# Wider score and value matmuls, constant matmuls between stages, and tile-by-tile ends in a two-layer decoder

**Profile.** How to read it: one execution, slowest core, us unless ns; L and a number is a source line. 1 busy time by engine, 2 the same in 40 slices (tenths; PEclk the granted TensorE clock), 3 DMA queues, 4 the chain that set the end, 5 groups by cost and what they waited for, 6 DMA issues and landing times.

```text
span 1734.5 us, 20865 instructions
## 1 busy us (share of the span) xinstructions
PE 1611.7 (93%) x7928; PEld 1374.8 (79%) x7928; DVE 1228.0 (71%) x1060; ACT 1009.2 (58%) x978; POOL 45.9 (3%) x77
## 2 busy tenths in 40 slices
PE   6999789999969899579999999999999999999993
PEld 6889678888859898458888888888888888888882
DVE  4755444444446554548888888888888888888884
ACT  4444344334333452247777777777777777777772
POOL 0010000000010000100000000000000000000001
PEclk9995789999989965779999999999999999999997
DMA  9673255555544110169999999999999999999992
GB/s 302 219 241 123 85 194 188 184 186 194 179 134 141 49 50 1 63 242 381 372 366 394 377 380 393 373 380 391 362 388 376 378 395 370 385 388 373 372 364 86
DMA packets 208358, 469.10 MB, mean 270 GB/s; under 512 B 11440, under 2 KB 34672, under 8 KB 208112
## 3 DMA queue, kind: packets, MB, share of 16 engines
q1 hardware_dynamic: 204192, 446.56, 71.4%
q0 software_dynamic: 1536, 16.78, 2.7%
q10 hardware_dynamic: 2576, 5.05, 0.8%
HBM read 461.02 MB, written 19.92 MB: 277 GB/s over the span
## 4 chain that ended last, share of the span: by engine, by line
PE 90%; DVE 5%; ACT 2%; DMA 1%; issue 1%; POOL 1%; ACTq 0%; POOLq 0%; DVEq 0%
PE ps L993 30%; PE ps L1000 15%; PE ps L1033 15%; PE ps L1041 7%; PE ps L689 3%; PE ps L690 3%; PE ps L691 3%; PE ps L1019 2%; PE ps L932 2%; PE ps L897 2%; PE ps L930 1%; PE ps L910 1%; PE ps L931 1%; PE ps L781 1%; DVE w_lo L1491 1%
## 5 line engine op out<-in xcount | busy, mean ns | idle before, releaser
L1491 DVE TENSOR_TENSOR w_lo<-raw,w_hi 128x2048 fp32r<-128x2048 f32 x410 | 936.0, 2288 | 274.9 <-ACT w_hi L1167 273.9
L1167 ACT ACTIVATE w_hi<-raw 128x2048 fp32r<-128x2048 f32 x410 | 783.5, 1915 | 363.0 <-PE ps L1000 228.2
L993 PE MATMUL ps<-w_hi,hg_hi 128*128 128x512 f32 x896 | 356.8, 398 | 1.4 <-DVE hg_lo L1934 1.4
L993 PE MATMUL ps<-w_hi,hg_lo 128*128 128x512 f32 x896 | 351.6, 392 | 0.0
L1000 PE MATMUL ps<-w_lo,hg_hi 128*128 128x512 f32 x896 | 241.2, 392 | 0.0
L993 PEld LDWEIGHTS ps<-w_hi,hg_hi 128*128 128x128 f32 x896 | 169.6, 189 | 35.9 <-DVE hg_lo L1934 1.8
L1000 PEld LDWEIGHTS ps<-w_lo,hg_hi 128*128 128x128 f32 x896 | 169.4, 189 | 35.8
L993 PEld LDWEIGHTS ps<-w_hi,hg_lo 128*128 128x128 f32 x896 | 169.9, 190 | 33.6
L1033 PE MATMUL ps<-w_hi,act_hi 128*128 128x512 f32 x576 | 178.4, 391 | 4.2 <-DVE act_lo L1831 4.2
L1033 PE MATMUL ps<-w_hi,act_lo 128*128 128x512 f32 x576 | 177.6, 390 | 0.0
L1041 PE MATMUL ps<-w_lo,act_hi 128*128 128x512 f32 x576 | 151.7, 390 | 0.0
(11 more groups left out here) (265 smaller groups left out, 1869.0 us busy)
## 6 DMA issues: line engine op xcount, KB each, us to landing
raw<-in_moe_w_gate_dram SPq DMA_DIRECT2D x112, 1024.0 KB, 7.4
raw<-in_moe_w_up_dram SPq DMA_DIRECT2D x112, 1024.0 KB, 7.1
raw<-in_moe_w_down_dram SPq DMA_DIRECT2D x112, 1024.0 KB, 7.3
raw<-in_w_in_dram SPq DMA_DIRECT2D x16, 1024.0 KB, 6.8
raw<-in_ffn_w_gate_dram SPq DMA_DIRECT2D x16, 1024.0 KB, 5.1
raw<-in_ffn_w_up_dram SPq DMA_DIRECT2D x16, 1024.0 KB, 5.1
raw<-in_ffn_w_down_dram SPq DMA_DIRECT2D x16, 1024.0 KB, 5.0
raw<-in_w_o_dram SPq DMA_DIRECT2D x8, 1024.0 KB, 6.7
```

Source lines behind the costliest of these rows:

```text
L993: pe.matmul(ps[:, bank + t, :], lhs(k, t)[i], hi, start=k == 0 and i == 0, stop=False, skip_group_check=True)
L1167: act.activation(w_hi[:, n % SPLITS, 0:words], raw[:, n % RING, 0:words], ACT.Copy).then_inc(hi_ready.sem, 1)
L1491: dve.tensor_tensor(w_lo[:, n % SPLITS, 0:words], raw[:, n % RING, 0:words], w_hi[:, n % SPLITS, 0:words].bitcast(F32), ALU.subtract).then ...
```

**Timings so far.**

| quantity | before |
|---|---|
| median of the timed runs | 1734.69 us |
| time of the profiled execution | 1736.35 us |
| its span | 1734.5 us |
| mean granted clock of TensorE | 0.929 |
| busy: TensorE matmuls, VectorE, ScalarE | 93%, 71%, 58% |
| share of the chain that ended last: TensorE, VectorE | 90%, 5% |
| granted clock, 110 to 120 us (attention of layer 0, early) | 1.00 |
| granted clock, 130 to 180 us (attention of layer 0, late) | 0.50 |
| granted clock, 600 to 620 us (attention of layer 1, early) | 1.00 |
| granted clock, 630 to 680 us (attention of layer 1, late) | 0.50 |
| granted clock, 800 to 1680 us (experts) | 1.00 |

**Computes.**

```python
for l in range(DEPTH):                       # DEPTH = 2
    h = _rmsnorm(x, g_pre_mix[l])
    m = _hybrid_mixer(h, ...)                # projection, three groups of heads, output projection
    x = x + _rmsnorm(m, g_post_mix[l])
    h = _rmsnorm(x, g_pre_ffn[l])
    if l % 2 == 0:
        f = _swiglu(h, ...)                  # dense, 4096 wide
    else:
        f = _moe(h, ...)                     # 8 experts of 3584, the top 2 of each token
    x = x + _rmsnorm(f, g_post_ffn[l])

# the attention of each head, in blocks of 128 queries
s = einsum(q, k) * scale - slope * dist      # masked where the key is ahead or out of the window
p = softmax(s)
o = einsum(p, v)
```

**Change tried.**

- Scores: the part for the near keys of groups A and C streams 256 columns where it streamed 128 (the second 128 land in unused columns of the same bank); the diagonal matmul comes last instead of first, and the sum is begun by the first matmul.
- Values: the high by low matmul streams both halves of the operand (128 columns) where it streamed one (64).
- `keep_clock`: matmuls of the identity with constants, 384 columns each, into a bank that is free: 6 ahead of the transposes of a stage in three places, 19 after the routing.
- Output projection and dense layer: the last piece does all of tile 0 ahead of tile 1, with a semaphore between, and the squares of the norm after it wait for their own tile.
- The last gathering has one semaphore for each tile; `rest_mixed(layer, 0)` goes ahead of `group_out(5)` on VectorE.

```diff
@@ pool @@
-                                    ).then_inc(y_back.sem, 16)
+                                    ).then_inc(y_back[t].sem, 16)
@@ scores @@
-                    pe.matmul(ps[:, j % 2, 0:SPAN], diag[:, halvings, :], spans[:, span, :], start=True, stop=False,
-                              skip_group_check=True)
-                    for dst, q0, n in ((ps[:, j % 2, 0:P], 0, P), (ps[:, j % 2, P:SPAN], P, S)):
+                    near = ps[:, j % 2, 0:P] if kind == "B" else view(ps, j % 2 * 512, [[SPAN, 2], [1, P]])
+                    for dst, q0, n in ((near, 0, P if kind == "B" else S), (ps[:, j % 2, P:SPAN], P, S)):
                         for i, (q, k) in enumerate(pairs):
-                            last = pe.matmul(dst, q[:, q0:q0 + P], k[:, 0:n], start=False, stop=(i == len(pairs) - 1),
-                                             skip_group_check=True)
+                            pe.matmul(dst, q[:, q0:q0 + P], k[:, 0:n] if n == P or q0 else k.rearrange("p (a n) -> p a n", a=2),
+                                      start=(q0 == 0 and i == 0), stop=False, skip_group_check=True)
+                    last = pe.matmul(ps[:, j % 2, 0:SPAN], diag[:, halvings, :], spans[:, span, :], start=False, stop=True,
+                                     skip_group_check=True)
@@ values @@
-                            pe.matmul(own, lhs[0], v[:, 1, :], start=False, stop=False, skip_group_check=True)
+                            pe.matmul(view(ps, (bank + t) * 512 + col + 256, [[-256, 2], [1, HEAD]]), lhs[0], v,
+                                      start=False, stop=False, skip_group_check=True)
@@ output_projection @@
-                    for kk in range(HALF_F):
+                    end = i == KD // HALF_F - 1
+                    order = [(kk, t) for kk in range(HALF_F) for t in range(NT)]
+                    for kk, t in sorted(order, key=lambda o: o[1]) if end else order:
...
+                        if end and (kk, t) == (HALF_F - 1, 0):
+                            last.then_inc(near_done.sem, 1)
@@ down, second half of the dense layer's last chunk @@
+                        for t in range(NT):
+                            for ff in range(HALF_F):
...
+                            if t == 0:
+                                last.then_inc(near_done.sem, 1)
@@ tensor @@
+            def keep_clock(count, bank):
+
+                for i in range(count):
+                    pe.matmul(ps[:, bank, 0:384], ident, con[:, 0:384], start=True, stop=True)
...
             for layer in range(DEPTH):
+                if layer:
+                    keep_clock(6, 0)
                 turn_h(2 * layer)
                 project(layer)
                 attention(layer)
                 output_projection(layer)
+                keep_clock(6, 4)
                 turn_h(2 * layer + 1)
                 if layer % 2 == 0:
                     dense()
                 else:
                     route()
+                    keep_clock(19, 4)
                     pe.wait_ge(over_ready.sem, 1)
                     moe_pass(0)
@@ scalar, post_norm @@
+                    elif t == 0:
+
+                        act.wait_ge(near_done.sem, b + 1)
+                    else:
+                        wait_piece(act, piece_used, (MIXER_AT[b // 2] + N_MIXER, DENSE_AT + 6 * DCH)[b % 2] - 1, 0)
@@ vector @@
+                rest_mixed(layer, 0)
                 group_out(5)
-                rest_mixed(layer, 0)
...
-                dve.wait_ge(y_back.sem, 16 * 2 * NT)
+                dve.wait_ge(y_back[t].sem, 16 * 2)
```

More of the change, by code:

```diff
@@ L383, in decoder_kernel @@
         mix_ready = stage("mix_ready", 4)
+        near_done = stage("near_done", 1)
         silu_ready = stage("silu_ready", 0)
@@ L411, in decoder_kernel @@
         y_whole = stage("y_whole", 0)
-        y_back = stage("y_back", 0)
+        y_back = [stage(f"y_back{t}", 0) for t in range(NT)]
         dve_chain = stage("dve_chain", 0)
@@ L927, in values @@
                             lhs = pt_hi[:, j % 2, at:at + P], pt_lo[:, j % 2, at:at + P]
-                            own = ps[:, bank + t, col:col + HEAD]
                             wide = view(ps, (bank + t) * 512 + col, [[256, 2], [1, HEAD]])
                             pe.matmul(wide, lhs[0], v, start=(i == 0), stop=False, skip_group_check=True)
-                            pe.matmul(own, lhs[0], v[:, 1, :], start=False, stop=False, skip_group_check=True)
+                            pe.matmul(view(ps, (bank + t) * 512 + col + 256, [[-256, 2], [1, HEAD]]), lhs[0], v,
+                                      start=False, stop=False, skip_group_check=True)
                             last = pe.matmul(wide, lhs[1], v, start=False, stop=(i == t), skip_group_check=True)
@@ L974, in output_projection @@
                     wait_piece(pe, lo_ready, n, 0)
-                    for kk in range(HALF_F):
+                    end = i == KD // HALF_F - 1
+                    order = [(kk, t) for kk in range(HALF_F) for t in range(NT)]
+                    for kk, t in sorted(order, key=lambda o: o[1]) if end else order:
                         k = HALF_F * i + kk
[L977 to L981, removed]
+                        lhs = [m[part][:, k % 4, t * P:(t + 1) * P] for m in (mix_hi, mix_lo)]
+                        for half in range(2):
+                            last = passes(ps[:, 2 * t + half, :], lhs,
+                                          piece_view(n, kk * D + half * 512, [[1, 512]]), k == 0, k == KD - 1)
+                        if end and (kk, t) == (HALF_F - 1, 0):
+                            last.then_inc(near_done.sem, 1)
                     last.then_inc(piece_used.sem, 1)
@@ L1025, in down @@
                 for half in range(2):
+                    if last_one and tiles == NT and half:
+                        wait_piece(pe, lo_ready, n + half, r)
+                        for t in range(NT):
+                            for ff in range(HALF_F):
+                                f = HALF_F * half + ff
+                                lhs = act_hi[:, t, f * P:(f + 1) * P], act_lo[:, t, f * P:(f + 1) * P]
+                                for c2 in range(2):
+                                    last = passes(ps[:, 4 + 2 * t + c2, :], lhs,
+                                                  piece_view(n + half, ff * D + c2 * 512, [[1, 512]]),
+                                                  False, f == FCH // P - 1)
+                            if t == 0:
+                                last.then_inc(near_done.sem, 1)
+                        last.then_inc(piece_used.sem, 1)
+                        continue
                     wait_piece(pe, hi_ready, n + half, r)
@@ L1344, in mixer @@
                     split(w_o_at + i, 0)
-                wait_piece(act, piece_used, w_o_at + 3, 0)
                 act.wait_ge(mixed_ready.sem, mixed_ready.at(layer, 2))
@@ L1395, in _ @@
                     split_w_in(1, 0, 1)
-                    wait_piece(act, piece_used, DENSE_AT + 6 * DCH - 1, 0)
                     post_norm(1, lambda t: ps[:, 4 + 2 * t:6 + 2 * t, :])
```

**Effect.** The edit saved 3.4% of the run time.

The changed kernel took 1673.93 us (median of ten runs, 1672.21 to 1678.0) against 1736.09 us (median of ten, 1713.07 to 1738.96): a ratio of 0.9658, 95% interval 0.9628 to 0.9689. Nine of the ten times of before lie at 1734.69 to 1738.96 us, one at 1713.07 us; the times after have no such second group.

The account below looks back on a forecast made before the run. TensorE was taken to set the end, at half clock where most of the change acts. Terms 43 + 7 + 4 + 3 - 3 = 54 us gave 1681 us, and 1684 with a late switch allowed for; range 1667 to 1722.

Parts of the forecast that it names:

- The clock in the attention: Sliding-window heads in both attentions: extra columns bring the clock back, 30 heads fall from 3.73 to about 2.3 us, 43 us.
- near the switch: Attention clock before the change: one of three times lay 21.6 us under the median, about one layer's heads at full clock.
- The price of the columns: Wider score and value matmuls: at one column a cycle, some 18 heads already at full clock lose 3 us.
- The order ahead of the output projection: Ahead of the output projection, behind the attention: the new order saves 2 us.
- Norm gaps: TensorE's waits for three norms: tile 0 finishing half a piece ahead takes some 2.3 us off each, 7 us.
- The last gathering by tile: At the end of the kernel: gathering by tile saves 2 us.
- Constant matmuls: Sixes fit in the wait at an estimated 3.7 us, the nineteen only just in 14.0 us; all give back perhaps 3 us.
- the feared 10 us of overrun: After the routing: the nineteen constant matmuls at half clock overrun by 10 us, part of the slow case of 1749 us.
- the late switch in one layer: In one layer, the clock switches late; an allowance made between the sum, 1681 us, and the forecast, 1684 us.

Follow-up runs that it names:

- the burst: Kernel before, matmuls still narrow, with six constant matmuls of 384 columns ahead of the scores of job 16 in each layer; 1708.04 us, ratio 0.9876.

**Why the prediction was right, and where its terms were off.**

The forecast was 1684 us, from a sum of 1681, with a range of 1667 to 1722; 1673.93 us were measured. The direction and the main cause held; several of the smaller terms did not. The single terms, with stretches of the profiled executions:

**The clock in the attention: forecast 43 us, measured 43 us. This is the main cause.** Before, TensorE dropped from 2.4 to 1.2 GHz ahead of the values of the ninth head in both layers and took 3.73 us a head to the end. With the value matmul alone widened, or the score matmuls alone, each attention took 63.6 us instead of 85.0, 21.4 us less in each layer; with the values widened the last eleven heads came 2.29 us apart on the mean, waits included, where 2.3 had been forecast. With the rest of the change and narrow matmuls, both profiled attentions took 81.4 us. The forecast called the kernel near the switch, from one time in three that was 21.6 us lower; the runs bear this out, as such times came up again (1714.55 to 1720.72 us) and the difference is one layer's 21.4 us.

What the forecast did not know is how the switch works. It took the columns as what *brings the clock back*. In the heads they kept it from falling: they carry it over two waits of 0.6 and 0.96 us that stand as before. Two runs with narrow matmuls show what those heads lack. With the two weight splits moved out of the attention, and so without these waits, the clock stayed at 1.00 through all score sums and fell only near the end. With six constant matmuls put into the middle, heads at 3.73 us went to 1.97 us and stayed there. That wide matmuls can also raise a fallen clock stands in one trace, of the changed kernel without constants: it fell at 627.0 us, among the last values of layer 1, and was back at 630.4 us, behind eight transposes and wide value matmuls alone. What is not settled is why one execution of a narrow kernel keeps its clock over the two waits and another does not: it did so in layer 0 of the profiled execution with the burst, ahead of the burst.

The Trainium skill, page "TensorE: Matmul & The Clock Gate", section "What's actually happening", has half rate as the default and activity as what releases it; the trace of the burst agrees, 0.50 ahead of it and 1.00 behind it. The Trainium skill, on the same page, section "A second HAM failure mode: psum-queue depth-cycling", has short idle times between groups of matmuls as one way in which the clock is lost and comes back again and again. The trace agrees with the loss, behind waits of 0.96 and 0.86 us; with narrow heads the clock did not come back.

**The price of the columns: forecast 3 us lost at full clock, measured none.** This step failed. It priced a column at one cycle. At full clock a head took 1.97 us narrow and 1.98 us wide, though it streams 448 columns more (a head of group C). In the timelines a group of three value matmuls takes 0.33 to 0.36 us from its start to the next group's in both kernels, with 64 or with 128 columns in the middle one: something other than the columns paces them, and the extra ones fill time that passed anyway. What paces them, the weight loads for one, was not isolated.

**The order ahead of the output projection: forecast 2 us, measured 5.4.** A term too small. With wide matmuls in the old order an attention took 63.6 us, in the changed kernel 60.9: 2.7 us in each layer, where the split of the first mixed rows no longer waits for VectorE to scale the last group: TensorE's wait for it went from 3.35 to 0.62 us.

**Output projections: not in the sum, measured 4.7 us.** They started at 0.50 before and now start at 1.00: 25.6 and 25.5 us became 23.2 each. The wide matmuls alone do not do this. With the values or the scores alone widened the attention ended at full clock, but the clock fell in or right behind the wait of 3.35 us ahead of the projection, and the projections took 24.4 to 25.2 us. The new order with narrow matmuls, the attention being at half clock, gave 24.0 and 24.1 us. It takes both: the clock kept in the heads, and the short wait. So the new order, forecast at 2 us, was worth more than the 5.4 us above.

**Norm gaps: forecast 7 us, measured 7.5.** Each of the three gaps shrank by 2.3 to 2.6 us: tile 0 is half a piece ahead, as forecast. **The last gathering by tile: forecast 2 us, measured 2.2.**

**Constant matmuls: forecast 3 us.** A gain of this size is not shown. The stages around them gained 2.2 us in all (dense 1.4, experts 2.5, projection and routing -1.7), but without constants the kernel took 1676.09 us, which the intervals do not tell from the full change, and its experts took 956.4 us against 956.0 us with them. Six took 4.0 us, where 3.7 had been forecast from 2.00 us for four of 256 columns; scaled by columns that time gives 4.5. The nineteen after the routing overran their wait by half a microsecond only: the clock came up while they ran, so that the feared 10 us of overrun did not come. The six ahead of the dense layer let it begin at full clock. In the gap between the layers six did not help: the projection behind them started at half clock, its matmuls 0.21 us apart, with and without them. Ahead of the routing they did harm: the router's matmuls ran at half clock, and without constants at full clock.

The terms missed, 3 + 3.4 + 4.7 us, make up the 11 us by which the span of the profiled executions shrank more than the 54 forecast: 65.0 us. The medians are 62.2 us apart. All three misses went the same way, so the range, and not the sum, held the result; the late switch in one layer, for which 3 us more had been allowed, was not seen.

**What to carry to other kernels.**

Read the granted clock by stretch before anything else: an engine at 0.50 shows as fully busy, and the largest term here, 43 of 65 us, was in a stretch where TensorE was busy all the time. Find the first wait behind which the clock is gone. It can be cured at either end, by moving the work that causes the wait or by streaming more columns in matmuls that are paced by something else; each was worth 40 to 44 us here by the medians. Cures of one fall do not add up: widening the values or the scores was each enough, and widening both gave no more. Look at the waits behind the stretch too: the clock kept in the heads was lost again in the 3.35 us wait ahead of the next stage until that was shortened as well. When a kernel's times fall into two groups, compare the distance between them with the stretches of the profile: it may be one stage that does or does not keep its clock.

**What was unexpected of the hardware.**

- The clock has a memory. The same narrow heads stayed at 3.73 us each to the end of the attention, some 55 us, and ran at 1.97 us each after one burst of 5.4 us.
- Two waits of 0.6 and 0.96 us, 3.2 us apart, were enough to lose it with narrow matmuls in most executions, and in each wide kernel profiled not enough. Near the end of an attention one wait of 0.86 us was enough, twice with narrow matmuls and once with wide ones; in the changed kernel it was not.
- 448 more columns in a head of 17 matmuls cost 0.01 us at full clock.
- The same wait does not always cost the clock: behind 3.27 us among the experts it fell in the profile with the constants and not in the one without.
